# Next-tile norm emitted between the pieces of the current tile's projection

## The chip, the cores and the metric

The kernel runs on the 8 NeuronCores of one Trainium2 chip, one program for all; each core takes half of the query chunks of one of four sequences. The metric is the device time of the slowest core, in microseconds (us).

## What is computed

One decoder layer on x (4, 8192, 1024). The reference, cut to the parts that the change touches and what stands around them:

```python
h = rmsnorm(x, norm_gain)                       # x * rsqrt(mean(x^2) + eps) * g
proj = h @ w_in
q_lat, kv_lat, k_rope, q_s, k_s, v_s, gate = jnp.split(proj, offs, axis=-1)
# group A, latent attention, causal over the sequence
q  = rmsnorm(q_lat, q_a_norm) @ w_q_b           # 8 heads of 64 + 32 (rotary)
kv = rmsnorm(kv_lat, kv_a_norm) @ w_kv_b        # 8 heads of 64 + 64
k_pe = rope(k_rope, positions)
# group B, sliding window of 128 with sinks; then both groups, gated
y = jnp.concatenate([o_a, o_b], axis=-1) * jax.nn.silu(gate)
out = rmsnorm(x + y @ w_out, final_norm)
```

## The kernel before, in words

The program of each core runs in stages with a barrier between them: weights and rotary tables; stage 1, keys (the latent of all 8192 positions, `p1_norm` and `p1_main`, 16 tiles of 512 tokens); stage 2, queries (the core's own 4096 positions, `p2_norm` and `p2_main`, 8 tiles of 512); the latent attention, some half of the time; and a last stage with the window attention, the gate and the output projection. The change is in stages 1 and 2. A small planner, `Prog`, keeps a list of instructions for each engine in the order in which the Python code emits them and works out the semaphore waits from the buffers that each reads and writes. So the order of the text is the order of each engine's queue, and an engine whose next instruction waits does nothing else meanwhile.

`norm_tile` makes one normalised tile: a load of 2 MB on SP's queue (L393) into XT, the squares on ScalarE (L394) into HT, eight ones-matmuls on TensorE (L399) that sum the squares over the model width into PSUM bank 0, ln and exp on ScalarE (L402, L404), and one VectorE multiply (L405) that overwrites HT with the normalised tile. XT and HT each have two buffers, taken by turns.

`p1_main(t)` reads HT of tile t: 24 matmuls (L418) into banks 2, 3 and 4, a square of bank 2 on ScalarE (L421), a ones-matmul (L422), ln and exp (L423, L424), and four VectorE operations (L425 to L433) that write the normalised key latent KVN and the rotated key rows of KT. `p2_main(t)` does the same with 16 matmuls (L456), two squares (L460), two ones-matmuls (L462), ln and exp (L463, L464) and two VectorE multiplies (L466); then for each of eight heads four matmuls (L474, L477), a ScalarE copy (L479) and three VectorE operations (L481, L484, L487).

In both stages the norm of tile 0 stands first, and then in each turn the whole norm of tile t+1 is emitted ahead of the whole main of tile t. `p3_pre` in the last stage uses `norm_tile` too, with tiles of 640.

Of the kernel before, what the change touches and what calls it, by code (L numbers as in the profile page):

```python
# [163 lines left out]
def build(S):  # L164
# [12 lines left out]
    def din(name, shape, dt=F32):  # L177
        return nc.dram_tensor(name, list(shape), dt, kind="ExternalInput").ap()

    xT_full = din("xT_full", [D_MODEL, S])  # L180
    xT_own = din("xT_own", [D_MODEL, NSL * 640])
# [56 lines left out]
    with ExitStack() as st:  # L238
        PSX = [st.enter_context(nc.psum_tensor("psx%d" % i, [128, 1024], F32)) for i in range(4)]

        def bank(i):
            return PSX[i // 2][:, (i % 2) * 512:(i % 2) * 512 + 512]
# [4 lines left out]
        PB = [Buf("psb%d" % i) for i in range(8)]  # L247
# [35 lines left out]
        HTs = [wa.get("ht%d" % i, [128, 8, 512], BF16) for i in range(2)]; bHTs = [Buf("ht0"), Buf("ht1")]  # L283
        bXTs = [Buf("xt0"), Buf("xt1")]
        RS = wa.get("rs", [128, 512], F32); bRS = Buf("rs")
        LNT = wa.get("lnt", [128, 512], F32); bLNT = Buf("lnt")
# [10 lines left out]
        XTs = [XT0, XT1]  # L297
# [91 lines left out]
            return nc  # L389
        rope_tables(pos_own, QWQ, QTAB, bQTAB)  # L390

        def norm_tile(src_ap, XTt, bXTt, HTt, bHTt, RSt, LNTt, ntok, ss_psx, bss):
            P.dma(lambda e: e.dma_start(out=XTt[:, :, 0:ntok], in_=src_ap.rearrange("(kc p) t -> p kc t", p=128)), writes=[bXTt])  # L393
            P.op("act", lambda e: e.activation(out=HTt[:, :, 0:ntok], in_=XTt[:, :, 0:ntok], func=AF.Square), reads=[bXTt], writes=[bHTt])  # L394
            for (a, b_) in ((0, min(ntok, 512)), (512, ntok)):
                if b_ <= a:
                    continue
                for kc in range(NKC):
                    P.op("pe", lambda e, kc=kc, a=a, b_=b_: e.matmul(ss_psx[:, a:b_], lhsT=ONES[:], rhs=HTt[:, kc, a:b_],  # L399
                                                                   start=(kc == 0), stop=(kc == NKC - 1)),  # L400
                         reads=[bHTt, bC], writes=bss)
            P.op("act", lambda e: e.activation(out=LNTt[:, 0:ntok], in_=ss_psx[:, 0:ntok], func=AF.Ln, bias=EPSC[:, 0:1], scale=1.0 / D_MODEL),  # L402
                 reads=bss + [bC], writes=[bLNT])
            P.op("act", lambda e: e.activation(out=RSt[:, 0:ntok], in_=LNTt[:, 0:ntok], func=AF.Exp, scale=-0.5), reads=[bLNT], writes=[bRS])  # L404
            P.op("dve", lambda e: e.tensor_tensor(out=HTt[:, :, 0:ntok], in0=XTt[:, :, 0:ntok],  # L405
                                                  in1=RSt[:, 0:ntok].unsqueeze(1).to_broadcast([128, 8, ntok]), op=ALU.mult),
                 reads=[bXTt, bRS], writes=[bHTt])

        def p1_norm(t):
            norm_tile(xT_full[:, t * 512:t * 512 + 512], XTs[t % 2], bXTs[t % 2], HTs[t % 2], bHTs[t % 2], RS, LNT, 512, PSX[0], [PB[0]])  # L410

        def p1_main(t):
            c0 = t * 512
            HT = HTs[t % 2]
            bHT = bHTs[t % 2]
            for (bk, lo, hi, M) in ((2, 0, 128, 128), (3, 128, 224, 96), (4, 224, 320, 96)):
                for kc in range(NKC):
                    P.op("pe", lambda e, kc=kc, bk=bk, lo=lo, hi=hi, M=M: e.matmul(bank(bk)[0:M, :], lhsT=W1[:, kc, lo:hi], rhs=HT[:, kc, :],  # L418
                                                                                start=(kc == 0), stop=(kc == NKC - 1)),
                         reads=[bHT, bC], writes=[PB[bk]])  # L420
            P.op("act", lambda e: e.activation(out=SQ2[:, 0, :], in_=bank(2), func=AF.Square), reads=[PB[2]], writes=[bSQ2])  # L421
            P.op("pe", lambda e: e.matmul(bank(5), lhsT=ONES[:], rhs=SQ2[:, 0, :], start=True, stop=True), reads=[bSQ2, bC], writes=[PB[5]])  # L422
            P.op("act", lambda e: e.activation(out=LNT2[:], in_=bank(5), func=AF.Ln, bias=EPSC[:, 0:1], scale=1.0 / 128), reads=[PB[5], bC], writes=[bLNT2])  # L423
            P.op("act", lambda e: e.activation(out=RS2[:], in_=LNT2[:], func=AF.Exp, scale=-0.5), reads=[bLNT2], writes=[bRS2])  # L424
            P.op("dve", lambda e, c0=c0: e.tensor_tensor(out=KVN[:, c0:c0 + 512], in0=bank(2), in1=RS2[:], op=ALU.mult),  # L425
                 reads=[PB[2], bRS2], writes=[bKVN])
            q = c0 // QWK
            off = c0 % QWK
            P.op("dve", lambda e, q=q, off=off: e.tensor_tensor(out=T1[64:96, :], in0=bank(3)[64:96, :], in1=KTAB[0][32 * q:32 * q + 32, off:off + 512], op=ALU.mult),
                 reads=[PB[3], bKTAB], writes=[bT1])  # L430
            P.op("dve", lambda e, q=q, off=off: e.tensor_tensor(out=T2[64:96, :], in0=bank(4)[64:96, :], in1=KTAB[1][32 * q:32 * q + 32, off:off + 512], op=ALU.mult),
                 reads=[PB[4], bKTAB], writes=[bT2])
            P.op("dve", lambda e, c0=c0: e.tensor_tensor(out=KT[64:96, c0:c0 + 512], in0=T1[64:96, :], in1=T2[64:96, :], op=ALU.add),  # L433
                 reads=[bT1, bT2], writes=[bKTr])

        p1_norm(0)
        for t in range(NT1):
            if t + 1 < NT1:
                p1_norm(t + 1)
            p1_main(t)  # L440

        P.barrier()
        if STOP_AFTER == 'p1':
# [1 line left out]
            return nc  # L445

        def p2_norm(t):
            norm_tile(xT_own[:, t * 640 + 128:t * 640 + 640], XTs[t % 2], bXTs[t % 2], HTs[t % 2], bHTs[t % 2], RS, LNT, 512, PSX[0], [PB[0]])

        def p2_main(t):  # L450
            c0 = t * 512
# [2 lines left out]
            for m in range(2):  # L454
                for kc in range(NKC):
                    P.op("pe", lambda e, kc=kc, m=m: e.matmul(bank(2 + m), lhsT=W2[:, kc, m * 128:(m + 1) * 128], rhs=HT[:, kc, :],  # L456
                                                              start=(kc == 0), stop=(kc == NKC - 1)),
                         reads=[bHT, bC], writes=[PB[2 + m]])
            for m in range(2):
                P.op("act", lambda e, m=m: e.activation(out=SQ2[:, m, :], in_=bank(2 + m), func=AF.Square), reads=[PB[2 + m]], writes=[bSQ2])  # L460
            for m in range(2):
                P.op("pe", lambda e, m=m: e.matmul(bank(5), lhsT=ONES[:], rhs=SQ2[:, m, :], start=(m == 0), stop=(m == 1)), reads=[bSQ2, bC], writes=[PB[5]])  # L462
            P.op("act", lambda e: e.activation(out=LNT2[:], in_=bank(5), func=AF.Ln, bias=EPSC[:, 0:1], scale=1.0 / 256), reads=[PB[5], bC], writes=[bLNT2])  # L463
            P.op("act", lambda e: e.activation(out=RS2[:], in_=LNT2[:], func=AF.Exp, scale=-0.5), reads=[bLNT2], writes=[bRS2])  # L464
            for m in range(2):
# [2 lines left out]
            q = c0 // QWQ  # L468
            off = c0 % QWQ
            for h in range(8):  # L470
                bq = 6 + (h % 2)
                bs = 4 if h % 2 == 0 else 1
                for m in range(2):
# [2 lines left out]
                for m in range(2):  # L476
# [10 lines left out]
                P.op("dve", lambda e, h=h, c0=c0: e.tensor_tensor(out=QT[64:96, h, c0:c0 + 512], in0=T1[64:96, :], in1=T2[64:96, :], op=ALU.add),  # L487
                     reads=[bT1, bT2], writes=[bQT[h]])

        p2_norm(0)  # L490
        for t in range(NSL):
            if t + 1 < NSL:
                p2_norm(t + 1)
            p2_main(t)

        P.barrier()
        if STOP_AFTER == 'p2':
# [13 lines left out]
        for i in range(16):  # L511
            k = i % 2
# [106 lines left out]
        XT3 = p3.get("xt3", [128, 8, 640], F32)  # L619
        HT3s = [p3.get("ht3_%d" % i, [128, 8, 640], BF16) for i in range(2)]; bHT3s = [Buf("ht3_0"), Buf("ht3_1")]  # L620
        gt1_off = p3.p
        GT1 = [p3.get("gt1_%d" % i, [128, 512], F32) for i in range(2)]; bGT1 = [Buf("gt1_0"), Buf("gt1_1")]
        RS3 = p3.get("rs3", [128, 640], F32)
        LNT3 = RS3
        bXT3 = Buf("xt3")
# [40 lines left out]
        for t in range(2):  # L666
            for g in range(2):
                k = t * 2 + g
# [14 lines left out]
                                                     start=(kc == 0), stop=(kc == NKC - 1)), reads=[bHT3, bW3], writes=[PB[bk]])  # L683

        def p3_pre(j):
            norm_tile(xT_own[:, j * 640:(j + 1) * 640], XT3, bXT3, HT3s[j % 2], bHT3s[j % 2], RS3, LNT3, 640, PSX[0], [PB[0], PB[1]])

        def p3_proj(j):
            HT3 = HT3s[j % 2]
# [76 lines left out]
        def out_block(j, i):  # L766
# [17 lines left out]
            P.dma(lambda e: e.dma_start(out=out_d[row0:row0 + 128, :], in_=OB[k][:]), reads=[bOB[k]])  # L784

        p3_pre(0)
        p3_proj(0)
        for j in range(NSL + 1):
# [108 lines left out]
def run(inputs, B, S):  # L897
    nc = build(S)
    in_maps = prep_inputs(inputs, B, S)
    res = run_bass_kernel_spmd(nc, in_maps, core_ids=list(range(2 * B)))  # L900
    return assemble(res.results, B, S)
# [4 lines left out]
```

How the kernel before makes its waits and increments, by code:

```python
            def body(engine):  # L140
                for fn, waits, inc in self.ops[engname]:
                    for k, v in waits:
                        engine.wait_ge(sems[k], v)
                    if fn is not None:
                        fn(engine).then_inc(sems[inc[0]], inc[1])
```

## Time and profile before

| | us |
|---|---|
| median of 2 runs (3010.43 to 3010.81) | 3010.62 |
| the profiled execution, its own time | 3028.45 |
| its span, slowest core (core 6) | 3026.9 |
| spans of the eight cores | 2993.3 to 3026.9 |

Busy time on core 6 over its span: TensorE 2127.4 us (70%), ScalarE 1773.9 (59%), VectorE 1396.0 (46%), GpSimd 324.5 (11%). A row of the timeline gives the start, the duration, the engine, the line, the operation with its tiles, how many instructions were merged into it, and in brackets the idle time of the engine before it and what ended it. TensorE's rows overlap a little, since matmuls are pipelined; starts are the safer reading.

### The profile page before, as it was taken

What the parts mean: (1) busy time and instruction counts of PE and PEld (TensorE: products, weight loads), DVE (VectorE), ACT (ScalarE), POOL (GpSimd) and SP (SyncE); (2) the same over time, 40 slices, a digit from 0 to 9 for tenths busy, and PEclk for the clock granted to TensorE, in tenths of its full rate; (3) what the DMA queues carried; (4) which work ended last, traced back from release to release, by engine and by line L of the source; (5) the groups of instructions that cost most, each with busy time, mean ns of one, the idle gap of its engine ahead of it and who ended that gap; (6) DMA issues with size and microseconds to landing.
All of it is one profiled execution on the core that took longest, in us unless ns stands there. A gap on an engine that the chain in (4) does not pass through costs nothing.

```text
span 3026.9 us, 34613 instructions; the slowest of 8 cores (2993.3 to 3026.9 us)
## 1 busy us (share of the span) xinstructions
PE 2127.4 (70%) x8608; PEld 755.6 (25%) x8608; DVE 1396.0 (46%) x1823; ACT 1773.9 (59%) x3168; POOL 324.5 (11%) x222
## 2 busy tenths in 40 slices
PE   0066656654886888989898989989157676667675
PEld 0022222221222223223232323232022222222221
DVE  1644446766448535264535444363134343334343
ACT  0144433323775788979797979979345444445452
POOL 0000000005999700000000000000100000000000
PEclk9977666766887899999999999999679898888897
DMA  3243331101000000000000000000420221221112
GB/s 82 62 139 132 118 111 56 56 12 46 1 1 1 1 1 1 1 1 1 1 1 1 1 1 1 1 1 1 156 109 15 77 85 40 72 77 60 59 56 77
DMA packets 52286, 129.65 MB, mean 43 GB/s; under 512 B 3712, under 2 KB 6016, under 8 KB 51968
## 3 DMA queue, kind: packets, MB, share of 16 engines
q1 hardware_dynamic: 52096, 127.43, 12.5%
q8 instruction: 81, 1.33, 0.2%
q14 instruction: 109, 0.89, 0.1%
HBM read 110.64 MB, written 16.78 MB: 42 GB/s over the span
## 4 chain that ended last, share of the span: by engine, by line
PE 53%; ACT 16%; DVE 14%; issue 9%; DMA 7%; ACTq 0%; DVEq 0%; POOL 0%; SPq 0%; POOLq 0%
PE psx L602 18%; PE psx L577 15%; ACT ht L394 4%; PE psx L399 4%; PE psx L418 4%; PE psx L682 3%; DVE pt L600 3%; ACT pt L597 3%; DMA xt<-xT_own 3%; PE psx L775 2%; DVE kt L563 2%; DVE rc L605 2%; PE psx L742 2%; ACT gt L720 1%; DMA stg<-w 1%
## 5 line engine op out<-in xcount | busy, mean ns | idle before, releaser
L597 ACT ACTIVATE pt<-psx 128x512 bf16<-128x512 f32 x2304 | 1162.0, 723 | 299.3 <-PE psx L577 284.1
L602 PE MATMUL psx<-pt,vp 128*128 128x512 bf16 x2304 | 908.3, 394 | 75.2 <-DVE pt L600 73.3
L577 PE MATMUL psx<-qt,kt 96*128 96x512 bf16 x2304 | 915.2, 397 | 0.0
L602 PEld LDWEIGHTS psx<-pt,vp 128*128 128x128 bf16 x2304 | 228.5, 99 | 733.8 <-issue 687.0
L600 DVE TENSOR_TENSOR pt<-pt,maskt 128x512 bf16<-128x512 bf16 x512 | 292.2, 588 | 233.8 <-ACT pt L597 213.5
L399 PE MATMUL psx<-ht,ones 128*128 128x512 bf16 (+1 forms) x320 | 114.8, 538 | 399.2 <-ACT ht L394 398.2
L563 DVE CAST kt<-psx 64x512 bf16<-64x512 f32 x128 | 81.9, 677 | 417.1 <-PE psx L561 416.8
L405 DVE TENSOR_TENSOR ht<-xt,rs 128x4096 bf16<-128x4096 f32 (+1 forms) x32 | 150.2, 4692 | 259.5 <-ACT rs L404 156.5
L577 PEld LDWEIGHTS psx<-qt,kt 96*128 96x128 bf16 x2304 | 229.5, 100 | 113.3 <-issue 39.6
L605 DVE RECIPROCAL rc<-psx 64x512 f32<-64x512 f32 x64 | 214.7, 3355 | 50.3 <-PE psx L602 48.3
L682 PE MATMUL psx<-ht,w 128*128 128x512 bf16 (+1 forms) x896 | 231.7, 415 | 7.5 <-DVE ht L405 7.5
L775 PE MATMUL psx<-wo,sg 128*128 128x512 bf16 x512 | 132.4, 407 | 69.7 <-DVE sg L722 51.7
L394 ACT ACTIVATE ht<-xt 128x4096 bf16<-128x4096 f32 (+1 forms) x32 | 122.2, 3818 | 68.8 <-DMA xt<-xT_own 68.8
L399 PEld LDWEIGHTS psx<-ht,ones 128*128 128x128 bf16 x320 | 38.7, 134 | 469.4 <-issue 467.5
L541 POOL TENSOR_TENSOR bias<-bias,tmpb 128x1024 f32<-128x1024 f32 x62 | 145.2, 2342 | 8.9
L742 PE MATMUL psx<-pts,vs 128*128 128x512 bf16 x128 | 52.4, 417 | 117.2 <-ACT pts L739 111.4
L568 PE MATMUL psx<-wkvb,kvn 128*128 128x64 bf16 x512 | 27.9, 202 | 150.5 <-DVE kt L563 150.5
L753 DVE TENSOR_TENSOR ys<-psx,rcs 64x128 bf16<-64x128 f32 x256 | 72.6, 284 | 122.8 <-ACT rcs L749 101.3
L682 PEld LDWEIGHTS psx<-ht,w 128*128 128x128 bf16 x896 | 92.5, 106 | 122.1 <-issue 51.0
L779 ACT ACTIVATE jnk<-rr 128x1024 bf16<-128x1024 f32 x32 | 33.8, 1056 | 150.4 <-DVE rr L777 150.4
L538 POOL TENSOR_TENSOR tmpb<-ind,diff 128x1024 f32<-128x1024 f32 x62 | 119.6, 1928 | 9.7 <-POOL ind L536 0.4
L663 POOL MEMSET vs<- 128x640 bf16 x1 | 0.6, 631 | 1091.0 <-DVE yt L606 1091.0
(121 smaller groups left out, 1862.3 us busy)
## 6 DMA issues: line engine op xcount, KB each, us to landing
xt<-xT_full SPq DMA_DIRECT2D x16, 2048.0 KB, 8.5
xt<-xT_own SPq DMA_DIRECT2D x8, 2560.0 KB, 11.1
xt<-xT_own SPq DMA_DIRECT2D x8, 2048.0 KB, 7.7
xo<-x_own SPq DMA_DIRECT2D x32, 512.0 KB, 4.1
out<-ob SPq DMA_DIRECT2D x32, 512.0 KB, 2.9
stg<-w SPq DMA_DIRECT2D x8, 896.0 KB, 5.2
mstg<-masks SPq DMA_DIRECT2D x16, 256.0 KB, 2.6
stg<-wo SPq DMA_DIRECT2D x8, 512.0 KB, 4.2
```

The costliest lines, as they stand in the source:

```text
L394: P.op("act", lambda e: e.activation(out=HTt[:, :, 0:ntok], in_=XTt[:, :, 0:ntok], func=AF.Square), reads=[bXTt], writes=[bHTt])
L399: P.op("pe", lambda e, kc=kc, a=a, b_=b_: e.matmul(ss_psx[:, a:b_], lhsT=ONES[:], rhs=HTt[:, kc, a:b_], start=(kc == 0), stop=(kc == NKC - ...
L405: P.op("dve", lambda e: e.tensor_tensor(out=HTt[:, :, 0:ntok], in0=XTt[:, :, 0:ntok], in1=RSt[:, 0:ntok].unsqueeze(1).to_broadcast([128, 8 ...
L541: P.op("pool", lambda e, t=t: e.tensor_tensor(out=BIAS[t][:], in0=BIAS[t][:], in1=TMPB[:], op=ALU.add), reads=[bBW, bBIAS], writes=[bBIAS])
L563: P.op("dve", lambda e, t=t, bk=bk: e.tensor_copy(out=KT[0:64, t * 512:(t + 1) * 512], in_=bank(bk)[0:64, :]), reads=[PB[bk]], writes=[bKT ...
L577: P.op("pe", lambda e: e.matmul(bank(sb), lhsT=KT[0:96, kb * 128:(kb + 1) * 128], rhs=QT[0:96, h, j * 512:(j + 1) * 512], start=True, stop ...
L597: P.op("act", lambda e: e.activation(out=PT[sb][:], in_=bank(sb), func=AF.Exp), reads=[PB[sb]], writes=[bPT[sb]])
L600: P.op("dve", lambda e: e.tensor_tensor(out=PT[sb][:], in0=PT[sb][:], in1=MASKT[:, mi, :], op=ALU.mult), reads=[bPT[sb], bMASK], writes=[b ...
L602: P.op("pe", lambda e: e.matmul(bank(ob), lhsT=VP[:, kb, :], rhs=PT[sb][:], start=(kb == 0), stop=(kb == last)), reads=[bVPg[kb // 8], bPT ...
L605: P.op("dve", lambda e: e.reciprocal(out=RC[so:so + 64, :], in_=bank(ob)[so:so + 64, :]), reads=[PB[ob]], writes=[bRC])
L682: P.op("pe", lambda e, kc=kc: e.matmul(bank(bk)[0:ncol, 0:ntok], lhsT=W3[:, kc, col0:col0 + ncol], rhs=HT3[:, kc, tok0:tok0 + ntok], start ...
L775: P.op("pe", lambda e, kc=kc, hf=hf, bk=bk: e.matmul(bank(bk), lhsT=SG[:, kc, i * 128:(i + 1) * 128], rhs=WO[:, kc, hf * 512:(hf + 1) * 51 ...
```

## The change

`norm_tile`, `p1_main` and `p2_main` become generators that yield between pieces, and `run_seq` takes one piece at a time in the order of a string: N is a piece of the norm of tile t+1, M one of the main of tile t. The pieces of the norm are: the load; the squares and the eight sums; ln, exp and the multiply. Those of `p1_main` are: the 24 matmuls; the square and the ones-matmul; the rest. Those of `p2_main` are: the 16 matmuls; the squares and ones-matmuls; ln, exp and L466; heads 0 to 3; heads 4 to 7. `p3_pre` runs its generator to the end at once. No operation, buffer or operand is changed.

```diff
+        def run_all(g):
+            for _ in g:
+                pass
+
+        def run_seq(order, gens):
+            for k in order:
+                if k not in gens:
+                    continue
+                try:
+                    next(gens[k])
+                except StopIteration:
+                    pass
+            for g in gens.values():
+                run_all(g)
+
         def norm_tile(src_ap, XTt, bXTt, HTt, bHTt, RSt, LNTt, ntok, ss_psx, bss):
             P.dma(...)
+            yield
             P.op("act", ... func=AF.Square ...)
...
                     P.op("pe", ... lhsT=ONES[:], rhs=HTt[:, kc, a:b_] ...)
+            yield
             P.op("act", ... func=AF.Ln ...)
...
-        p1_norm(0)
+        run_all(p1_norm(0))
         for t in range(NT1):
+            gens = {"M": p1_main(t)}
             if t + 1 < NT1:
-                p1_norm(t + 1)
-            p1_main(t)
+                gens["N"] = p1_norm(t + 1)
+            run_seq("NMMNMN", gens)
...
             for h in range(8):
+                if h % 4 == 0:
+                    yield
...
-        p2_norm(0)
+        run_all(p2_norm(0))
         for t in range(NSL):
+            gens = {"M": p2_main(t)}
             if t + 1 < NSL:
-                p2_norm(t + 1)
-            p2_main(t)
+                gens["N"] = p2_norm(t + 1)
+            run_seq("NMMNMMNM", gens)
...
-            norm_tile(xT_own[:, j * 640:(j + 1) * 640], XT3, ...)
+            run_all(norm_tile(xT_own[:, j * 640:(j + 1) * 640], XT3, ...))
```

## Rows read from the trace of the kernel before

**Rows 1.** Cores: span and mean granted TensorE clock of two cores.

```profile
core 5: 3006.7 us, clock 0.862
core 6: 3026.9 us, clock 0.862
```

**Rows 2.** Windows, cores 0 and 6: window, its length, busy PE, PEld, DVE, ACT, POOL, PEclk, DMA share, GB/s.

```profile
160.65:381.80 221.15, 140.85 (x516) 62.02 (x514) 109.06 (x79) 99.46 (x92) 0.00 (x0) 0.84 0.40 133
396.80:642.50 245.70, 146.58 (x457) 55.73 (x456) 173.60 (x216) 92.99 (x119) 0.00 (x0) 0.78 0.15 52
...
160.65:406.71 246.06, 165.60 (x520) 69.79 (x520) 110.00 (x80) 99.45 (x92) 0.00 (x0) 0.72 0.36 120
```

**Rows 3.** Waits, core 0, stage 1 and stage 2: total us, times, longest us.

```profile
PE psx L399 <- ACT ht L394: 73.2, 14, 5.5
...
PE psx L399 <- ACT ht L394: 28.1, 7, 5.2
```

**Rows 4.** Timeline, core 0, one turn of stage 1.

```profile
349.71 5.34 PE L418 MATMUL psx<-ht,w 128*128 128x512 bf16 x24
...
351.61 4.42 DVE L405 TENSOR_TENSOR ht<-xt,rs 128x4096 bf16<-128x4096 f32 x1 [5.97 <-PE psx L418]
351.70 0.60 ACT L421 ACTIVATE sq<-psx 128x512 bf16<-128x512 f32 x1 [0.26 <-PE psx L418]
...
354.89 0.38 PE L422 MATMUL psx<-sq,ones 128*128 128x512 bf16 x1
355.37 0.69 ACT L423 ACTIVATE lnt<-psx,eps 128x512 f32<-128x512 f32 x1 [3.07 <-PE psx L422]
...
356.74 3.60 ACT L394 ACTIVATE ht<-xt 128x4096 bf16<-128x4096 f32 x1
...
359.06 0.68 DVE L433 TENSOR_TENSOR kt<-t,t 32x512 bf16<-32x512 f32 x1
...
360.48 3.27 PE L399 MATMUL psx<-ht,ones 128*128 128x512 bf16 x8 [5.21 <-ACT ht L394]
```

**Rows 5.** Timeline, core 0, TensorE: longest burst, shortest burst, last projection of stage 1.

```profile
244.67 3.57 PE L399 MATMUL psx<-ht,ones 128*128 128x512 bf16 x8 [5.21 <-ACT ht L394]
...
254.53 0.38 PE L422 MATMUL psx<-sq,ones 128*128 128x512 bf16 x1
...
302.68 3.16 PE L399 MATMUL psx<-ht,ones 128*128 128x512 bf16 x8 [5.21 <-ACT ht L394]
...
310.86 0.38 PE L422 MATMUL psx<-sq,ones 128*128 128x512 bf16 x1
...
371.65 5.34 PE L418 MATMUL psx<-ht,w 128*128 128x512 bf16 x24 [2.50 <-DVE kvn L425]
```

**Rows 6.** Timeline, core 0, the start of stage 1.

```profile
155.17 4.43 DVE L405 TENSOR_TENSOR ht<-xt,rs 128x4096 bf16<-128x4096 f32 x1 [11.09 <-ACT rs L404]
158.65 3.49 PE L399 MATMUL psx<-ht,ones 128*128 128x512 bf16 x8 [6.44 <-ACT ht L394]
```

**Rows 7.** Timeline, core 0, stage 2: first L405, then the last tile.

```profile
398.71 4.42 DVE L405 TENSOR_TENSOR ht<-xt,rs 128x4096 bf16<-128x4096 f32 x1 [16.98 <-ACT rs L404]
...
614.62 3.62 PE L456 MATMUL psx<-ht,w 128*128 128x512 bf16 x16
...
618.39 0.60 ACT L460 ACTIVATE sq<-psx 128x512 bf16<-128x512 f32 x1 [1.19 <-PE psx L456]
...
619.82 0.69 ACT L463 ACTIVATE lnt<-psx,eps 128x512 f32<-128x512 f32 x1 [0.83 <-PE psx L462]
...
624.19 0.69 DVE L481 SCALAR_TENSOR_TENSOR t<-psx,qtab 32x512 f32<-32x512 f32 x1 [1.31 <-PE psx L474]
...
637.96 0.69 DVE L481 SCALAR_TENSOR_TENSOR t<-psx,qtab 32x512 f32<-32x512 f32 x1
```

**Rows 8.** Timeline, core 6, TensorE: the 24 projections of one tile.

```profile
384.68 6.48 PE L418 MATMUL psx<-ht,w 128*128 128x512 bf16 x24
```

**Rows 9.** DMA issues of the page: KB each, median us to landing.

```profile
xt<-xT_full SPq DMA_DIRECT2D x16, 2048.0 KB, 8.5
```

More of the change, by code:

```diff
@@ L409, in p1_norm @@
         def p1_norm(t):
-            norm_tile(xT_full[:, t * 512:t * 512 + 512], XTs[t % 2], bXTs[t % 2], HTs[t % 2], bHTs[t % 2], RS, LNT, 512, PSX[0], [PB[0]])
+            return norm_tile(xT_full[:, t * 512:t * 512 + 512], XTs[t % 2], bXTs[t % 2], HTs[t % 2], bHTs[t % 2], RS, LNT, 512, PSX[0], [PB[0]])
         def p1_main(t):
@@ L420, in p1_main @@
                          reads=[bHT, bC], writes=[PB[bk]])
+            yield
             P.op("act", lambda e: e.activation(out=SQ2[:, 0, :], in_=bank(2), func=AF.Square), reads=[PB[2]], writes=[bSQ2])
             P.op("pe", lambda e: e.matmul(bank(5), lhsT=ONES[:], rhs=SQ2[:, 0, :], start=True, stop=True), reads=[bSQ2, bC], writes=[PB[5]])
+            yield
             P.op("act", lambda e: e.activation(out=LNT2[:], in_=bank(5), func=AF.Ln, bias=EPSC[:, 0:1], scale=1.0 / 128), reads=[PB[5], bC], writes=[bLNT2])
@@ L447, in p2_norm @@
         def p2_norm(t):
-            norm_tile(xT_own[:, t * 640 + 128:t * 640 + 640], XTs[t % 2], bXTs[t % 2], HTs[t % 2], bHTs[t % 2], RS, LNT, 512, PSX[0], [PB[0]])
+            return norm_tile(xT_own[:, t * 640 + 128:t * 640 + 640], XTs[t % 2], bXTs[t % 2], HTs[t % 2], bHTs[t % 2], RS, LNT, 512, PSX[0], [PB[0]])
         def p2_main(t):
@@ L458, in p2_main @@
                          reads=[bHT, bC], writes=[PB[2 + m]])
+            yield
             for m in range(2):
@@ L462, in p2_main @@
                 P.op("pe", lambda e, m=m: e.matmul(bank(5), lhsT=ONES[:], rhs=SQ2[:, m, :], start=(m == 0), stop=(m == 1)), reads=[bSQ2, bC], writes=[PB[5]])
+            yield
             P.op("act", lambda e: e.activation(out=LNT2[:], in_=bank(5), func=AF.Ln, bias=EPSC[:, 0:1], scale=1.0 / 256), reads=[PB[5], bC], writes=[bLNT2])
@@ L470, in p2_main @@
             for h in range(8):
+                if h % 4 == 0:
+                    yield
                 bq = 6 + (h % 2)
@@ L685, in p3_pre @@
         def p3_pre(j):
-            norm_tile(xT_own[:, j * 640:(j + 1) * 640], XT3, bXT3, HT3s[j % 2], bHT3s[j % 2], RS3, LNT3, 640, PSX[0], [PB[0], PB[1]])
+            run_all(norm_tile(xT_own[:, j * 640:(j + 1) * 640], XT3, bXT3, HT3s[j % 2], bHT3s[j % 2], RS3, LNT3, 640, PSX[0], [PB[0], PB[1]]))
         def p3_proj(j):
```

## The prediction

> **What bounds the kernel now.** First the cores: the spans run up to 3026.9 us, on core 6 [rows 1]. The change touches only two stages ahead of the attention, so the next view is busy time by stage: stage 1 (16 tiles, `p1_norm`/`p1_main`) takes 221 us on core 0, stage 2 (8 tiles, `p2_norm`/`p2_main`) 246 us [rows 2]. The busiest engine is TensorE in stage 1 (140.85 of 221.15 us, 64%) and VectorE in stage 2 (173.60 of 245.70, 71%): neither is full, so a chain of waits sets both. Everything behind stage 2 stands behind a barrier and keeps its order.
>
> The waits say where the chain breaks: TensorE waits for ScalarE's squares of the next tile (L394) before the sums of squares (L399), 14 times and 73.2 us in stage 1, 7 times and 28.1 us in stage 2 [rows 3]. That is the gap the change wants to fill.
>
> The timeline of one tile shows the cycle of before [rows 4]. The reader is to see three things. After `p1_main`'s last matmul (L422, 354.89) ScalarE does L423, L424 and then L394 of the tile after next, and only then do the sums start, at 360.48: 5.59 us from L422 to the sums. Second, the long VectorE multiply L405 (4.42 us) runs at 351.61, under the projections of the other tile (L418, 349.71 on): it costs nothing. Third, L405 is one whole tile ahead of the projection that reads its result. Period: (360.48 - 158.65)/14 = 14.42 us [rows 4, 6].
>
> **The change, part by part.** No instruction is added or removed; DMAs keep their order on SP's queue, alone on it, and their loads are freed by the same L405 of two tiles back. A load lands in 8.5 us [rows 9], and in the new order has a tile and some 4 us more, 21 us, until L394 wants it: costed at nothing, hidden by the tile before, and exposed only from twice its length on. `p3_pre` drains the generator at once and is the old order: nothing.
>
> *Stage 1.* The new order per tile is: 24 projections of t, square L421 and ones matmul L422 of t, then squares L394 and sums L399 of t+1, then L423, L424 and VectorE's L425 to L433 of t, then L402, L404 and L405 of t+1. The next thing on TensorE's queue is projection t+1, which reads what L405 has just made. So the tile-ahead is gone: L405 lies bare between two tiles, and nothing is queued on TensorE that could cover it. What is removed is the 5.59 us ahead of the sums; what is new is everything from L422 to L405's end. Worked out from p, the start of the projections:
>
> - TensorE. Each burst of before runs 8 sums and 24 projections up to L422: 8.18 us at the shortest (302.68 to 310.86), 9.86 at the longest (244.67 to 254.53) [rows 5], in the mean 14.42 - 5.59 = 8.83. The burst starts at the lower clock (eight sums in 3.57 us, with the tail of the last; 512 columns at the 1.2 GHz level are 0.427 each) and goes on at the upper (24 projections in 354.89 - 349.71 = 5.18, 0.216 each, 2.4 GHz). In the new order the eight sums come last, at the upper clock, 8 x 0.216 = 1.73. L422 then starts at p + 6.45 to 8.13, mean 7.10. L423 follows 0.48 later [rows 4]: p + 7.58, at most 8.61.
> - ScalarE. L421 waits for the first eight projections: 8 x 0.427 = 3.42, plus the 0.26 that rows 4 show above eight fast ones (351.70 - 349.71 - 1.73), plus 0.60 of its own; L394 takes 3.60 and ends at p + 7.8. L423 now stands behind it. So L423 starts at p + 7.9, as the mean of the later of two; ends p + 7.3 and 8.5.
> - VectorE. From L423 to the end of L433: 359.06 + 0.68 - 355.37 = 4.37 [rows 4]. L405 stands behind that: 0.05 to start, 4.43, and 0.15 until TensorE runs (behind L394 that lag is 360.48 - 356.74 - 3.60 = 0.14). The other input of L405 is earlier: sums end near p + 7.5 + 1.73 + 0.4 = 9.6, and L402 to L405 is 1.64 [rows 4], so 11.3 against 12.3.
> - Sum: 7.9 + 4.37 + 0.05 + 4.43 + 0.15 = 16.9 us per tile (16.3 to 17.5) against 14.42.
>
> The stage: projection 0 can start when L405 of tile 0 ends, 155.17 + 4.43 + 0.15 = 159.75 [rows 6]; 15 periods later, at 159.75 + 253.5 = 413.3, projection 15 starts. Before, it starts at 371.65 [rows 5]: +41.6 us (32.6 to 50.6). Projection 15 then comes out of an idle stretch and not warm, so its 24 take 7.1 + 0.4 and not 5.18: +2.
>
> *Stage 2.* Here projection t+1 does not wait for L405: the multiply is queued between heads 3 and 4 of tile t, long before. But it stands in VectorE's queue, and the heads are bound by VectorE, three operations each. Of what was in front, the sums now run under L463, L464 and L466; the squares L394 stay on the chain, since L463 stands behind them on ScalarE. From q, the start of the 16 projections, on the rows of the last tile, which has no norm beside it [rows 7]: second square ends at 618.39 + 0.60 - 614.62 = 4.37; L394 adds 3.55, L463 at 7.9 and not at 5.2; L463 to the first head's L481 is 624.19 - 619.82 = 4.37; that to the L481 of head 6 is 13.77; L405 adds 4.48; the next q is 0.2 before that L481. Sum 30.3 with all 16 projections at the upper clock. At the lower they cost 16 x 0.21 = 3.4 more and the sums hold head 0 up by 0.3: 34.0. TensorE idles some 5 us under L405, so a part of them will be slow: I take 31.8. From the end of L405 of tile 0, 398.71 + 4.43 + 0.15 = 403.3, seven tiles: 403.3 + 222.6 = 625.9 against 614.62: +11 us (+1 to +27).
>
> Together +41.6 + 2 + 11 = +55 us (+36 to +81) for a core like core 0. Core 6, the slowest of the profile, has projections of 6.48 us and not 5.34 [rows 8] and a stage 1 longer by 24.9 us (246.06 against 221.15) [rows 2]. In the new order most of that slack disappears behind L394: it gains at least 44 - 25 = 19, and at most 24 x 0.046 x 16 = 18 more; with stage 2, +30 to +48. The sum on the profiled execution itself, 3028.45: 3028 + 40 = 3068. The median shown, 3010.62, is 18 us lower and so has no core like core 6; its slowest is one like core 5 (3006.7) [rows 1], which gets the +55: 3062 to 3066. Both sums meet; I take 3064.
>
> **A rule against the row.** Rows 3 show a regular gap, and rows 2 two regimes with idle engines in both. The Trainium skill, "Perfetto Trace Analysis", section "Optimization Strategy", says that performance may be improved by interleaving regimes whose busiest engines differ, and to fill the gaps of the engine that one optimises. By that rule the change takes the gap of rows 3 away and the time is that of the first rival, 2909 us; by the rows it trades the gap for a longer one, 3064.
>
> **The rivals.**
> 1. *The gap is filled* (the other side). If the squares and L405 of t+1 were done before projection t ends, both waits of rows 3 vanish: 3010.6 - 73.2 - 28.1 = 2909 us. For it: both engines have the time. Against: L394 stands behind L421 on ScalarE, which needs eight projections of t; squares, 8 sums, L402, L404 and L405 are then at least 3.6 + 1.7 + 1.6 + 4.4 = 11.3 us, where projections 9 to 24 cover 16 x 0.427 = 6.8 at most. It decides at L394's start: only before p - 4 would it hold. 4%.
> 2. *The clock stays up.* If TensorE kept its upper clock over the gap, L394 would end at p + 1.99 + 0.6 + 3.5 = 6.1, the period would be 6.2 + 9.0 = 15.2, stage 1 +16, stage 2 +1: 3028. For it: projection 15 of before stayed fast after a gap of 2.5 us [rows 5]. Against: after gaps over 5 us every burst of rows 5 begins slow, and the new gap is about 7. 5%.
> 3. *The clock never rises.* All 24 projections at 0.427 put L423 at 10.7, the period at 19.7: +84, with stage 2 +27: 3121. For it: the idle share of a tile grows. Against: the unbroken burst (projections, ones, sums) is as long as before. 6%.
>
> **How the numbers follow.** My forecast (L405 and L394 on the chain) holds 85%. Its own ends are 3033 (a slowest core like 6, everything at the lower end: +22) and 3091. About 2% (60 us, 3071) is what a measurement of this kernel can tell from no change. Of the 85, 60 lie under 3071 and 25 above it, since the upper ends of stage 2 and of the period both go over. With the rivals: faster 4%, within 2% 65%, slower 31%. Range for 8 in 10: 3036 to 3085, which leaves out rivals 1, 2 and 3 (15%) and the forecast's last ends.
>
> **What would show it.** Right: L405's idle time is ended by L404 or follows L433, and L418 appears in the waits as waiting for DVE L405, 15 times, about 5 to 7 us each; L399's wait for L394 is near zero in stage 1; ones to next projection 9 us; period 16.9. In stage 2, L474 of heads 5 or 6 waits for VectorE over L405. Wrong: a period under 15, L405 under L418 again, or 24 projections in 5.3 us from the first.

## The result, and the profile after

The changed kernel takes 3062.2 us (median of 11 runs) against 3010.91 (10 runs of the kernel before): ratio 1.0166, 95% interval 1.0137 to 1.0195. In some executions the cores of one die show a lower granted clock and take some per cent longer: the medians in this document hold them, the ratios leave them out. The changed kernel is slower by 51 us, and by less than the 2% at which this document calls a difference. The forecast was 3064 us, "within 2%".

The profiled execution of after took 3051.73 us, its span is 3050.2 on core 7. Two cores of after (span, mean granted TensorE clock):

```profile
core 6: 3044.5 us, clock 0.875
core 7: 3050.2 us, clock 0.868
```

Where the time went, by stage, from the first load of one stage on SP's queue to the first load of the next (us, one execution of each kernel):

| kernel | stage 1 | stage 2 |
|---|---|---|
| before, core 0 | 262.2 | 260.6 |
| after, core 0 | 309.4 | 272.2 |
| before, mean of cores 0 to 5 | 264.2 | 261.3 |
| after, mean of cores 0 to 5 | 309.8 | 269.8 |
| before, mean of cores 6 and 7 | 284.9 | 266.4 |
| after, mean of cores 6 and 7 | 309.5 | 269.3 |

The waits of after, core 0, stage 1 (engine and line, released by; us in total, times, longest us), which answer to [rows 3]:

```profile
PE psx L435 <- DVE ht L422: 115.2, 16, 7.5
...
PE psx L415 <- ACT ht L410: 0.9, 2, 0.6
```

The wait that the change went for is gone: TensorE waited 73.2 us for the squares, now 0.9. In its place TensorE waits 115.2 us, 16 times, for the multiply (L422, before L405), for which it never waited inside the stage. L408 to L422 are now the norm, L435 to L452 `p1_main`.

One settled tile of after, core 0 (start, duration, engine, line, operation; in brackets the idle time before it and what ended it), beside [rows 4]:

```profile
331.32 7.78 PE L435 MATMUL psx<-ht,w 128*128 128x512 bf16 x24 [7.26 <-DVE ht L422]
334.99 0.60 ACT L439 ACTIVATE sq<-psx 128x512 bf16<-128x512 f32 x1 [9.37 <-PE psx L435]
335.48 3.61 ACT L410 ACTIVATE ht<-xt 128x4096 bf16<-128x4096 f32 x1
338.94 0.38 PE L440 MATMUL psx<-sq,ones 128*128 128x512 bf16 x1
339.23 1.89 PE L415 MATMUL psx<-ht,ones 128*128 128x512 bf16 x8
339.41 0.69 ACT L442 ACTIVATE lnt<-psx,eps 128x512 f32<-128x512 f32 x1 [0.33 <-PE psx L440]
...
343.10 0.68 DVE L452 TENSOR_TENSOR kt<-t,t 32x512 bf16<-32x512 f32 x1
...
343.81 4.42 DVE L422 TENSOR_TENSOR ht<-xt,rs 128x4096 bf16<-128x4096 f32 x1
348.38 7.78 PE L435 MATMUL psx<-ht,w 128*128 128x512 bf16 x24 [7.26 <-DVE ht L422]
```

The reader is to see three things. The squares (335.48) and the sums (339.23) now run where they were meant to run, the squares under the projections and the sums right behind them. The multiply (343.81) runs when TensorE has nothing: its 4.42 us stand between the end of L452 and the next projections at 348.38. And those begin at the lower clock in every tile: from the first of them to L439, which reads the first eight, it is 3.67 us (334.99 - 331.32), where it was 1.99 with eight fast ones (351.70 - 349.71, [rows 4]). The tile is 348.38 - 331.32 = 17.06 us; before it was 14.42.

The whole stage, first and last projection (core 0), and the same line on core 6:

```profile
161.95 7.14 PE L435 MATMUL psx<-ht,w 128*128 128x512 bf16 x24 [7.53 <-DVE ht L422]
...
416.65 7.78 PE L435 MATMUL psx<-ht,w 128*128 128x512 bf16 x24 [7.26 <-DVE ht L422]
```

```profile
349.14 7.78 PE L435 MATMUL psx<-ht,w 128*128 128x512 bf16 x24 [7.26 <-DVE ht L422]
```

Stage 2 of after, core 0: one turn, from the multiply between two heads to the next projections, squares, and the multiply of the turn after:

```profile
540.68 4.43 DVE L422 TENSOR_TENSOR ht<-xt,rs 128x4096 bf16<-128x4096 f32 x1
545.14 0.69 DVE L505 SCALAR_TENSOR_TENSOR t<-psx,qtab 32x512 f32<-32x512 f32 x1
546.08 1.06 PE L498 MATMUL psx<-qn,wqb 128*96 128x512 bf16 x2 [4.64 <-DVE t L505]
...
550.03 4.26 PE L476 MATMUL psx<-ht,w 128*128 128x512 bf16 x16
...
554.94 3.61 ACT L410 ACTIVATE ht<-xt 128x4096 bf16<-128x4096 f32 x1
...
558.45 0.68 ACT L485 ACTIVATE lnt<-psx,eps 128x512 f32<-128x512 f32 x1
...
562.53 0.69 DVE L505 SCALAR_TENSOR_TENSOR t<-psx,qtab 32x512 f32<-32x512 f32 x1 [1.03 <-PE psx L498]
...
571.47 4.42 DVE L422 TENSOR_TENSOR ht<-xt,rs 128x4096 bf16<-128x4096 f32 x1
...
580.82 4.23 PE L476 MATMUL psx<-ht,w 128*128 128x512 bf16 x16
```

TensorE stands still 4.64 us under the multiply, since the next head's bank is freed by L505, which is queued behind it on VectorE; and L485 (558.45) starts only when the squares of the next tile are through. Projections to projections: 580.82 - 550.03 = 30.79 us.

### The profile page after: what moved, and what is told of

Its sections match the earlier page's. It is cut to its first block, busy times and chain, and to the rows that moved or that the text cites. A ratio compares the mean times of both kernels' runs of the same rounds, so it can differ in the third digit from the quotient of the medians.

```text
span 3050.2 us, 34566 instructions; the slowest of 8 cores (3033.4 to 3050.2 us)
## 1 busy us (share of the span) xinstructions
PE 2108.7 (69%) x8608; PEld 749.4 (25%) x8608; DVE 1396.5 (46%) x1823; ACT 1772.3 (58%) x3168; POOL 324.4 (11%) x222
## 4 chain that ended last, share of the span: by engine, by line
PE 50%; DVE 19%; ACT 13%; issue 9%; DMA 7%; DVEq 0%; ACTq 0%; POOL 0%; SPq 0%; POOLq 0%
PE psx L627 18%; PE psx L602 15%; PE psx L435 4%; DVE ht L422 4%; PE psx L707 3%; DVE pt L625 3%; DMA xt<-xT_own 3%; ACT pt L622 3%; PE psx L800 2%; DVE kt L588 2%; ACT ht L410 2%; PE psx L415 2%; DVE rc L630 2%; PE psx L767 2%; DMA stg<-w 1%
## 5 line engine op out<-in xcount | busy, mean ns | idle before, releaser
L415 PE MATMUL psx<-ht,ones 128*128 128x512 bf16 (+1 forms) x320 | 88.7, 442 | 312.0 <-ACT ht L410 311.1
L422 DVE TENSOR_TENSOR ht<-xt,rs 128x4096 bf16<-128x4096 f32 (+1 forms) x32 | 150.1, 4692 | 141.0 <-ACT rs L421 140.3
L435 PE MATMUL psx<-ht,w 128*96 128x512 bf16 (+1 forms) x384 | 125.3, 502 | 116.8 <-DVE ht L422 116.8
```

## The experiments

**Which stage.** The strings of pieces are undone one at a time.

```diff
 # s1_only: stage 2 back in the old order
-            run_seq("NMMNMMNM", gens)
+            run_seq("NNNMMMMM", gens)
 # s2_only: stage 1 back in the old order
-            run_seq("NMMNMN", gens)
+            run_seq("NNNMMM", gens)
```

> Stage 1 in the new order, stage 2 in the old one. My theory (in stage 1 the squares and the long multiply L422 stand bare between two tiles, in stage 2 the multiply stands in VectorE's queue; the two losses are independent): stage 1 costs +44 to +47 us, so about 3056, and stage 1's period stays 17.06 us. Rival A (the loss is mostly stage 2's, whose heads wait for the multiply): near 3020. Rival B (the stages share a cause, such as a clock that stays low afterwards): the two single changes do not add up to the +51 of both.

> Stage 1 in the old order, stage 2 in the new one. My theory: +11 us, about 3022; stage 2 from its first load to the first mask load 272 us against 261. Rival A: near 3050. Rival B: not the difference between both changes and stage 1 alone.

Measured: the new order in stage 1 alone 3060.99 us, ratio 1.0155 (1.0119 to 1.0191), its stage 1 on core 0 309.9 us and its stage 2 261.3. In stage 2 alone 3020.19 us, ratio 1.0031 (1.0012 to 1.0050), stages 263.9 and 268.8. The two losses add to 1.86%, and both together cost 1.66% with an interval that holds the sum: the runs show no part that the two stages share, and five sixths of the loss are stage 1's.

**Is it the multiply's place in VectorE's queue?** A rival to the theory: the multiply is late only because L444 to L452 of the tile stand ahead of it; ahead of them it might be free again.

```diff
-            run_seq("NMMNMN", gens)
+            run_seq("NMMNNM", gens)
```

> As the changed kernel, but in stage 1 ln, exp and multiply of tile t+1 (L419, L421, L422) are emitted ahead of the key tail of tile t (L442 to L452). Rival C (the multiply is late because it stands behind the key tail on VectorE, 2.8 us of it): the period falls by most of that, to 14.3 or 15, and the time by 30 to 40 us, to about 3025. My theory: the multiply can start only after sums, ln and exp, which gives 0.95 us per tile, and then the first projection bank is not free until L444 behind the multiply has read it, which takes 0.75 of that back: period 16.85, time 3059, and a new wait of L435 for L444.

Measured: 3066.14 us, ratio 1.0176 (1.0145 to 1.0207). Its core 0, stage 1: one wait, and four rows of the timeline.

```profile
PE psx L435 <- DVE kvn L444: 105.7, 15, 7.4
```

```profile
332.99 7.79 PE L435 MATMUL psx<-ht,w 128*128 128x512 bf16 x24 [7.03 <-DVE kvn L444]
...
344.52 4.43 DVE L422 TENSOR_TENSOR ht<-xt,rs 128x4096 bf16<-128x4096 f32 x1 [9.57 <-ACT rs L421]
348.98 0.69 DVE L444 TENSOR_TENSOR kvn<-psx,rs 128x512 bf16<-128x512 f32 x1
349.82 7.91 PE L435 MATMUL psx<-ht,w 128*128 128x512 bf16 x24 [7.03 <-DVE kvn L444]
```

The rival falls: it wanted some 3025, and the theory's 3059 is the nearer. The multiply starts 11.53 us after the projections (344.52 - 332.99) where it was 12.49 (343.81 - 331.32): less than a microsecond earlier, because its factor (L421) has to come through the sums of the same turn. And bank 2, which the next projections write, is read by L444, and L444 now stands behind the multiply, which takes most of that back: the tile is 16.83 us (349.82 - 332.99). Swapping two pieces changes the name of the wait (DVE kvn for DVE ht) and leaves 105.7 us of it. So this slot is no better; that a turn between the multiply and its reader is what is missing is tried below.

**Does the multiply lie bare, as claimed?** Its work is halved in stage 1, in either kernel; each text says what is left out.

```diff
-            P.op("dve", ... out=HTt[:, :, 0:ntok], in0=XTt[:, :, 0:ntok],
-                        in1=RSt[:, 0:ntok].unsqueeze(1).to_broadcast([128, 8, ntok]), op=ALU.mult)
+            nk = 4 if ... src_ap.tensor.name == xT_full.tensor.name else 8
+            P.op("dve", ... out=HTt[:, 0:nk, 0:ntok], in0=XTt[:, 0:nk, 0:ntok],
+                        in1=RSt[:, 0:ntok].unsqueeze(1).to_broadcast([128, nk, ntok]), op=ALU.mult)
```

> The changed kernel, with the multiply of stage 1 (L422) made on 4 of the 8 slices only, so 2.2 us and not 4.43; the other half of each key tile stays un-normalised (part of the computation is left out). My theory (in the new order the multiply lies bare between two tiles): all of the 2.2 us comes back in each of 15 tiles, 33 us, time near 3028, period 14.85. Rival D (the time of a tile is set by when the clock rises): the period moves by clearly less than 2.2.

> The kernel before, with the same half multiply in stage 1 (the same part left out). My theory: there the multiply is under the projections of the other tile, so it gives nothing: 3010, within 0.2%. If the multiply was on the chain already before, up to 33 us.

Measured: in the changed kernel ratio 1.0057 (1.0020 to 1.0093), 3031.28 us, stage 1 on core 0 274.9 instead of 309.4: 34.5 us for 16 multiplies that are each 2.2 shorter (35). In the kernel before ratio 1.0009 (0.9973 to 1.0045), and its stage 1 takes 265.0 us in the mean of cores 2 to 7, where the kernel before took 264.2 in the mean of cores 0 to 5 (the two cores left out of each were granted a lower clock in stage 1, 0.76 to 0.77 in the mean against 0.85 to 0.86). The same edit is worth all of its time in the one order and nothing that shows in the other. That is the claim itself: hidden before, on the chain after.

In stage 2 the same is done in the changed kernel (`xT_own` in place of `xT_full`), in one execution, of which only the stage is read:

> The changed kernel, with the multiply of stage 2 (L422) made on 4 of the 8 slices only (part of the computation is left out). My theory for stage 2 (the multiply stands in VectorE's queue between heads 3 and 4, and VectorE sets the pace there): all of the 2.2 us comes back in 7 tiles, stage 2 from its first load to the first mask load goes from 272 to 257 us, stage 1 stays at 309. Rival (stage 2's loss is L410 ahead of L485 alone, and the multiply hides): stage 2 stays at 270 or above.

Measured: stage 2 on core 0 255.6 us instead of 272.2. The 16.6 us are 7.5 times 2.2, and there are 8 multiplies: there too the multiply's whole time is on the chain of after. Whether it was on the chain of before in stage 2 was not tried.

**Clock or order?** The new tile has a stretch of 7.26 us in which TensorE idles, and begins each tile at the lower clock. To part the two, ones-matmuls that nothing reads fill that stretch; bank 6 is free in stage 1.

```diff
+            if t + 1 < NT1:
+                for f in range(30):
+                    P.op("pe", ... e.matmul(bank(6), lhsT=ONES[:], rhs=HTs[t % 2][:, 0, :], ...)
```

> As the changed kernel, with 30 ones-matmuls on the current tile, written to a bank that stage 1 does not use, emitted behind the sums of each tile of stage 1: TensorE is busy under the multiply and should keep its upper clock. Nothing of the output depends on them. My theory: then L410 ends at 6.1 us after the first projection and not at 7.8, the period falls from 17.06 to 15.2 and the time by 28 us, to 3034; the multiply stays bare and the rest of the loss stays. Rival D (the loss is the lower clock after the longer idle stretch): the period falls to that of before, 14.4, or under it, and stage 1's whole loss goes, to about 3015.

Measured: the stage as meant, core 0 of that kernel:

```profile
340.23 5.34 PE L435 MATMUL psx<-ht,w 128*128 128x512 bf16 x24 [0.36 <-DVE ht L422]
...
350.61 4.42 DVE L422 TENSOR_TENSOR ht<-xt,rs 128x4096 bf16<-128x4096 f32 x1
355.18 3.18 PE L435 MATMUL psx<-ht,w 128*128 128x512 bf16 x14 [0.36 <-DVE ht L422]
```

All 24 projections take 5.34 us, and the tile takes 355.18 - 340.23 = 14.95 us with the multiply still bare in it. Stage 1 is 276.4 us, 33 less. So both the tile and the stage bear out the theory (15.2 was worked out) and not rival D. The whole time does not show it as cleanly: of four runs (3040.61 to 3101.38 us) the ratio rests on two, 3040.61 and 3054.67, and is 1.0119 (1.0071 to 1.0166), some 14 us under the changed kernel and not 28. In the profiled execution what stands behind stage 2 took 2355.2 us in the mean over the cores, where it took 2345.9 in after; no instruction differs there, and "What stays open" below comes back to it.

The same for the order of before, so that both orders are seen at one clock. The first version of it answered another question:

```diff
+            if t + 1 < NT1:
+                for f in range(22):
+                    P.op("pe", ... e.matmul(bank(6), lhsT=ONES[:], rhs=HTs[t % 2][:, 0, :], ...)
```

> The kernel before, with 22 ones-matmuls on the current tile, to a bank that stage 1 does not use, behind L422 of each tile of stage 1, so that TensorE keeps its upper clock over the gap of 5.6 us. Nothing of the output depends on them. My theory: 32 matmuls at 0.216 and the gap of 5.59 give a period of 12.5 and not 14.4, so 27 us less, 2984; compared with the filled changed kernel (14.95) the order alone then costs 2.4 us per tile at one and the same clock. Rival D: the two filled kernels have one period.

Measured: 3062.41 us, ratio 1.0148 (1.0113 to 1.0184), slower instead of faster. Core 0, stage 1: a wait, and a row of the timeline (L443 is the filler).

```profile
ACT ht L394 <- PE psx L443: 45.7, 14, 3.3
```

```profile
334.32 3.62 ACT L394 ACTIVATE ht<-xt 128x4096 bf16<-128x4096 f32 x1 [3.29 <-PE psx L443]
```

The fillers read HT of tile t, and in the old order the squares of tile t+2 overwrite that buffer next: they had to wait for work that nobody reads. So the run answers nothing about the clock. With a weight, which nothing overwrites, as data:

```diff
+                for f in range(36):
+                    P.op("pe", ... e.matmul(bank(6)[:, 0:320], lhsT=ONES[:], rhs=W1[:, 0, :], ...)
```

> The kernel before, filled again, now with 36 ones-matmuls of 320 columns on the weights of stage 1 behind L422, so that no engine waits for a buffer that they read (in the first filling the squares L394 did: 45.7 us, 14 times). My theory: TensorE stays at its upper clock, the period is 12.5 us and stage 1 235 us and not 262, so 27 us less, 2984. Then order against order at one clock is 14.95 against 12.5. Rival D (at one clock both orders cost the same): a period near 15.

Measured: 2993.45 us, ratio 0.9931 (0.9895 to 0.9966), stage 1 on core 0 240.9 us: 21 us less than before, where 27 were expected, since the first turn (14.05 us) and the last (10.29, against 8.06 before) do not gain. Rows of its core 0:

```profile
336.70 1.89 PE L399 MATMUL psx<-ht,ones 128*128 128x512 bf16 x8 [0.32 <-ACT ht L394]
338.42 5.34 PE L418 MATMUL psx<-ht,w 128*128 128x512 bf16 x24
...
340.32 4.43 DVE L405 TENSOR_TENSOR ht<-xt,rs 128x4096 bf16<-128x4096 f32 x1 [4.37 <-PE psx L418]
```

The multiply (340.32) runs under the projections (338.42 on), everything of TensorE at the upper clock; projections follow at 325.93 and 338.42, 12.49 us apart. Now the parts are clear, in us per tile of stage 1 on core 0 (a mean over the stage on the left, a settled tile on the right; the settled tile of after is 17.06 on the left):

| | clock as it comes | TensorE kept busy |
|---|---|---|
| order of before | 14.42 | 12.49 |
| order of after | 16.98 | 14.95 |

The order costs 2.46 at the upper clock and 2.56 as it comes. The clock costs about 2 us in either order, so the difference between the orders is not the clock's.

**If a tile of distance is what is missing, more of it should help.** The squares of t+2, the sums and the multiply of t+1 and the projections of t in one turn, with a third buffer for HT (in the place of a table that is filled later) and a second set of PSUM banks; in stage 2 the parts are dealt among the heads.

```diff
+        HR = [HTs[0], HTs[1], HT3X]
...
             if t + 1 < NT1:
+                sums(t + 1)
+                fin(t + 1)          # ln, exp, multiply
+                if t + 3 < NT1:
+                    load(1, t + 3)
+            p1_proj(t)              # banks 2 to 4 or 5 to 7 by turns
+            p1_ones(t)
+            if t + 2 < NT1:
+                sq(t + 2)
+            p1_tail(t)
```

> A version in which the norm runs two tiles ahead, with a third buffer for the normalised tile (in the space of a table that is filled later): the squares of t+2 run under the projections of t, the sums and the multiply of t+1 under or ahead of the projections of t, with a second set of projection banks; in stage 2 the projections, squares and ln/exp of t+1 are emitted between the heads of t, with a second buffer for the scaled latent. My theory (both stages are bound by the chain through squares and multiply): stage 1 goes to what loads and engines need, about 10 us per tile and not 14.4, and stage 2 to VectorE's 24.5 us per tile and not 30.7: 55 and 40 us less than before, near 2915. If the loads of eight cores at once take longer than 8.5 us, stage 1 stays near 13 and the time near 2960.

Measured: 2956.55 us, ratio 0.9791 (0.9746 to 0.9837). Faster than both, and less than expected. Two of its waits (core 0, 160 to 320 us) and two rows of stage 2 tell why:

```profile
ACT ht L396 <- DMA xt<-xT_full: 20.6, 6, 5.5
...
ACT ht2x L396 <- DMA xt<-xT_full: 12.3, 3, 6.1
```

```profile
479.24 0.69 DVE L538 SCALAR_TENSOR_TENSOR t<-psx,qtab 32x512 f32<-32x512 f32 x1 [1.49 <-PE psx L531]
...
487.36 0.68 DVE L544 TENSOR_TENSOR qt<-t,t 32x512 bf16<-32x512 f32 x1 [2.32 <-ACT qt L536]
```

The loads, hidden until then, are late next: the squares waited 32.9 us for them (20.6 + 12.3). In stage 2 VectorE stands still behind TensorE, where the projections of t+1 stand ahead of a head, and behind ScalarE, where the squares of t+2 do. So the last kernel has a third load buffer in stage 1, and in stage 2 puts the squares of t+3 and the projections of t+1 under the multiply, when VectorE is busy anyway.

```diff
+        XR = [XTs[0], XTs[1], XT2]
...
-                if t + 3 < NT1:
-                    load(1, t + 3)
+                if t + 4 < NT1:
+                    load(1, t + 4)
...
             if n2:
                 fin(t + 2)
+                if t + 3 < NSL:
+                    sq(t + 3)
+            p2_head(t, 5)
+            p2_head(t, 6)
+            if n1:
+                p2_proj(t + 1)
```

> The two-tiles-ahead version with what its trace showed mended: a third buffer for the loaded tile in stage 1 (there L396 waited for loads), and in stage 2 the squares of t+3 and the projections of t+1 under the multiply of t+2, where ScalarE and TensorE stood idle. My theory: stage 1 goes from 225 us to about 195, since loads of 8.7 us or TensorE set the period, and stage 2 from 248 to 225, VectorE's 24.5 per tile: near 2900. If eight cores cannot load 2 MB each in under 11 us, stage 1 stays at 225 and the time near 2930.

Measured: 2891.69 us, ratio 0.9589 (0.9554 to 0.9624): 4.1% faster than before. Stage 1 on core 0 takes 192.3 us, stage 2 220.3. Its windows (length; busy PE, PEld, DVE, ACT, POOL with counts; PEclk, DMA share, GB/s), and the multiplies of two turns of stage 2, core 0:

```profile
160.00:300.00 140.00, 115.33 (x490) 54.68 (x491) 103.50 (x72) 96.78 (x88) 0.00 (x0) 0.95 0.74 195
330.00:550.00 220.00, 128.85 (x458) 50.20 (x458) 176.36 (x225) 88.08 (x117) 0.00 (x0) 0.83 0.20 69
```

```profile
432.42 4.42 DVE L412 TENSOR_TENSOR ht2x<-xt,rs 128x4096 bf16<-128x4096 f32 x1
...
456.63 4.43 DVE L412 TENSOR_TENSOR ht<-xt,rs 128x4096 bf16<-128x4096 f32 x1
```

TensorE is busy 82% of stage 1 (115.33 of 140) where it was 64% [rows 2], at a granted clock of 0.95; VectorE is busy 80% of stage 2 (176.36 of 220), and a turn takes 24.2 us. This is the overlap that the change was written for. It came with third buffers, a second set of banks and a new order together. What each of them is worth was not parted, and not every order within two buffers was tried; the wait of the first filled kernel shows what stands against one with more distance, since with two buffers the squares of tile t+2 cannot start until the last reader of tile t is through.

## Why the prediction was right, step by step

**L405 bare between two tiles.** Right. The waits name it (115.2 us, 16 times, 7.2 us each, where "15 times, about 5 to 7 us" stood), and halving it gives back 34.5 us in after and nothing that shows in before. The terms, from the start p of the projections of the tile shown: the squares end at p + 7.77 (predicted 7.8), L442 starts at p + 8.09 (7.9), L452 ends at p + 12.46 (7.9 + 4.37 = 12.27), the next projections start at p + 17.06. Over the stage (416.65 - 161.95)/15 = 16.98 us a tile, predicted 16.9. One reading shifts: of the two that L423 was to wait for, the squares were expected last in the mean, and in the settled tile it is the ones-matmul. L440 starts at p + 7.62 (338.94), where 7.10 was the mean and 6.45 to 8.13 the range, and L442 sits idle 0.33 us behind it, with the squares done. So the slow start of the projections stands on the chain there and the squares just beside it; with the clock held up they are on it again: in the first filled kernel L442 starts at 346.21, as the squares end (342.71 + 3.61).

**The stage.** Projection 15 starts at 416.65, predicted 413.3. Of the 3.4 us, 2.2 are the start (projection 0 at 161.95, not 159.75: the first multiply came at 157.38 and not at 155.17) and 1.2 the period. Against before that is +45.0, where 41.6 was predicted; the slow projections at the end of the stage add 2.2, as the step "not warm, +2" had it. The loads, costed at nothing, stayed hidden: in the turns of the stage the squares start with no idle time of ScalarE before them.

**Stage 2.** The steps hold, with errors of up to 0.6 us that nearly cancel. From q, the projections at 550.03: L485 starts at q + 8.42 (7.9: a part of the projections is slow, 4.26 us for 16 against 3.62 in [rows 7]); L485 to the first L505 is 4.08 (4.37); that to the L505 of head 6, the multiply included, 17.90 (18.25), since that one starts at 580.43; and the next projections start 0.39 behind it, where 0.2 ahead was taken. That is 30.79 against 30.3 with all projections fast. The turn is 31.34 us in the mean from 453.64 to 673.00, predicted 31.8. For the stage +11 was predicted; core 0 shows +11.6, the cores 0 to 5 +8.5 in the mean. How many of the projections are slow, which the step named as open, moves with the turn: the 16 take 6.33 us in the first and 4.22 in the last two.

**The sum, core by core.** A core like core 0 was to get +55 (the upper end of its range adds up to +80, not +81); the two stages of cores 0 to 5 grew by 45.6 + 8.5 = 54.1 us in the mean, and the median by 51.3.

**Core 6** is the term that was mis-sized. +30 to +48 was predicted for it, and its two stages grew by 22.7 (286.8 to 309.5) and 1.7 us (268.0 to 269.7), 24.4 in all; on core 7 it was 26.5 and 4.0. The profiled execution came to 3051.73 and not to 3068, so that both sums met at 3064 was luck: the route by a core like core 5 in the median held, the one by core 6 did not. What made core 6 slow is in rows 2: its mean granted clock in stage 1 is 0.72, against 0.84 on core 0. A stretch of its projections before, the same in after, and one of core 7 in the run with the halved multiply of stage 2, whose stage 1 is that of after (windows as in rows 2):

```profile
337.00:347.00 10.00, 6.97 (x27) 3.21 (x25) 5.76 (x4) 4.70 (x6) 0.00 (x0) 0.81 0.19 49
337.10:347.20 10.10, 4.77 (x22) 2.16 (x20) 5.30 (x5) 5.38 (x5) 0.00 (x0) 1.00 0.47 149
337.00:347.20 10.20, 6.57 (x25) 2.89 (x23) 3.90 (x5) 6.73 (x6) 0.00 (x0) 0.81 0.36 127
```

So a granted clock of 0.81, between the two levels, goes with an execution and some of its cores, not with core 6, and it was absent there in after. Where it is present in the new order, on the core of the third line (mean granted clock of its stage 1 0.70, against 0.80 on core 0 of that execution), stage 1 takes 310.2 us against 308.3; in the old order cores 6 and 7 took 284.9 in the mean against 264.2. It costs some 20 us in the old order and 2 in the new. The slack is swallowed, as the step said, and of the "at most 18 more" for slow projections about 2 are left; the +11 of stage 2 fell to 1.7 because core 6 had been slow there too (268.0 against 260.6).

**The rivals.** The gap filled (2909): no; the wait for the squares did vanish, as its condition says, but the multiply did not come with it. The Trainium skill, "Perfetto Trace Analysis", section "Optimization Strategy", had been read for that rival: interleaving regimes may help. The change interleaves pieces of two tiles inside each stage, not the two stages, so that sentence is not put to the test as it stands; this interleaving cost 1.66%. The same section also says that a gap which repeats on the engine can mean too few buffers for the next tile; the last kernel, in which stage 1 went from 262.2 to 192.3 us with third buffers and a second set of banks, agrees with that. The clock stays up (3028): no, every tile of after starts slow; but its price per tile was right, since the kernel in which the clock was held up took 14.95 us a tile where 15.2 was worked out. The clock never rises (3121): no, the eight sums at 339.23 take 1.89 us, which is the upper clock.

**What stays open.** Behind stage 2, where no instruction was moved, the mean over the cores went from 2353.6 to 2345.9 us, 5 of the 7.7 us in the attention stage. It is more than the 3 us between +54 and +51. The traces of the other runs, which leave that part as it is, say that this need not come from the change: there the same mean lies between 2349.9 and 2362.3 us, so one execution differs from another by more than 7.7. What makes it vary is not shown.

## What to carry to other kernels

Before a reordering that fills a wait, write down for each long instruction how far ahead of its reader it runs: a 4.42 us multiply that cost nothing one tile ahead cost all of its time, 16 times over, once its reader came next. This loop, chained through several engines, was not repaired by either order of pieces within a turn that was tried; it was by a turn more of distance, which took more buffers, and then the load that had been hidden was the next to be late. Where the clock is suspected, run both orders with the engine kept busy: here both gained 2 us a tile, and the difference between them stayed.

## What the runs showed of the hardware that was not expected

Work that nobody reads made the kernel before faster by 0.7%: with 36 unread matmuls a tile the projections all run at the upper clock (24 in 5.34 us), and the tile goes from 14.42 to 12.49 us. What the fillers read matters: with fillers on a buffer that the squares overwrite, the squares waited 3.29 us a tile and the kernel lost 1.5%.

Loads of 2 MB took longer to land in the last kernel. Before, it was 8.5 us [rows 9]; in the last kernel, whose core 0 moves 195 GB/s in stage 1, the page of DMA issues has

```profile
xt<-xT_full SPq DMA_DIRECT2D x11, 2048.0 KB, 14.1
xt2x<-xT_full SPq DMA_DIRECT2D x5, 2048.0 KB, 15.2
```

The pace alone does not show in this: with a third buffer most loads are issued while the one before is still on its way (on core 0 every one but the first and the fourth), where before they came one at a time from the third on. With fillers in the order of before, at 12.49 us a tile and with one load at a time, the page has 8.6 us.

Cores of one execution, and of one die, differ in their granted clock: in the kernel before 24 projections took 5.34 us on core 0 and 6.48 on core 6 [rows 4, 8], with stage 1 at 0.84 and 0.72 [rows 2], while core 5, of the same die as core 6, took 265.5 us for its stage 1 where core 6 took 286.8. In the changed kernel they took 7.78 us on both core 0 and core 6, slow at the start of each tile.
